# First head's rotary turn as a permutation product, with two buffers and a new order of groups

### Which function is being tuned?

```python
def rope_partial(x, cos, sin):          # x: (..., 64), 16 of the 64 are turned
    half = ROPE_DIM // 2                # ROPE_DIM = 16
    x1 = x[..., :half]
    x2 = x[..., half:ROPE_DIM]
    rest = x[..., ROPE_DIM:]
    return jnp.concatenate([x1 * cos - x2 * sin, x2 * cos + x1 * sin, rest], axis=-1)

q, k, v = jnp.split(h @ w_in, 3, axis=-1)
q = rope_partial(q.reshape(B, T, H, 2, dh), cos, sin) * (dh ** -0.5)
k = rope_partial(k.reshape(B, T, H, 2, dh), cos, sin)
```

### What does the change do?

For the first head alone (h = 0) the rows are exchanged by a matmul with a 128 x 128 permutation matrix that is zero outside the 16 rows of each half (`permb`, loaded with the constants), into PSUM bank 6 or 7 (`pe_turn`). VectorE multiplies that bank with the sines (`dve_sin_part`), and GpSimd only adds (`pool_rotate_sum_0`). `qn`, `t1` and `t2` have two buffers each for this head. The groups come in the order 0, 4, 1, 5, 2, 6, 3, 7; six of them stand ahead of the v tiles and the last two between v tiles 11 and 12. SyncE moves no rows for this head. The other seven heads keep their way. Left out below: the list of semaphore names (`art` and `asn` are new) and a wait's index in `sp_rotate`, which becomes `(1, 0)`.

```diff
@@ -206,8 +206,18 @@
 
 
 FILL = att_fill()
-HEAD_0 = [("pa", g) for g in range(3)] + [("v", t) for t in range(8)] + [("pa", g) for g in range(3, 8)] + [
-    ("v", t) for t in range(8, 16)]
+GROUPS_0 = 0, 4, 1, 5, 2, 6, 3, 7
+HEAD_0 = [("pa", 0)] + [item for a, b in zip(GROUPS_0[:5], GROUPS_0[1:6]) for item in (("pa", b), ("rot", a))] + [
+    ("v", 0), ("rot", 6)] + [("v", t) for t in range(1, 12)] + [("pa", 3), ("pa", 7), ("rot", 3), ("v", 12), ("rot", 7)] + [
+    ("v", t) for t in range(13, 16)]
+
+
+def before_0(g, back):
+
+    at = GROUPS_0.index(g) - back
+    return GROUPS_0[at] if at >= 0 else None
+
+
 NALL = len(FILL) + 3
 O_LAST = {p: max(s for s, parts in enumerate(FILL) for part in parts for item in part if item[:2] == ("o", p))
           for p in range(4)}
@@ -226,7 +236,7 @@
 
 
 def pa_bank(h, g):
-    return 6 if h else g % 2
+    return 6 if h else GROUPS_0.index(g) % 2
 
 
 def v_bank(p, tt):
@@ -691,6 +701,14 @@
         ins.then_inc(*T.done("apa", h, g))
 
 
+def pe_turn(pe, T, B, free, g):
+
+    b = 6 + GROUPS_0.index(g) % 2
+    claim(pe, T, free, b, "asn", g)
+    pe.wait_ge(*T.need("aqn", 0, g))
+    pe.matmul(B.PS[b], B.permb, B.qn0[GROUPS_0.index(g) % 2], start=True, stop=True).then_inc(*T.done("art", g))
+
+
 def pe_v_group(pe, T, B, free, p, tt):
     blk = BIDX[("att", p)]
     wt = B.wsl[SLOT[blk]]
@@ -784,6 +802,8 @@
         if kind == "pa":
             pe_qk_group(pe, T, B, free, 0, n, 0)
             pe_qk_group(pe, T, B, free, 0, n, 1)
+        elif kind == "rot":
+            pe_turn(pe, T, B, free, n)
         else:
             pe_v_group(pe, T, B, free, 0, n)
     for b in range(6):
@@ -1056,13 +1076,18 @@
 def act_qn(act, T, B, h, g):
 
     act.wait_ge(*T.need("apa", h, g))
-    if (h, g) != (0, 0):
-        act.wait_ge(B.rotsem, 64 * (8 * h + g))
+    if h == 0:
+        if before_0(g, 2) is not None:
+            act.wait_ge(*T.need("art", before_0(g, 2)))
+        act.activation(B.qn0[GROUPS_0.index(g) % 2], B.PS[pa_bank(h, g)], AF.Copy).then_inc(*T.done("aqn", h, g))
+        return
+    if (h, g) != (1, 0):
+        act.wait_ge(B.rotsem, 64 * (8 * h - 8 + g))
     act.activation(B.qn, B.PS[pa_bank(h, g)], AF.Copy).then_inc(*T.done("aqn", h, g))
 
 
 def act_att(act, T, B):
-    for g in range(8):
+    for g in GROUPS_0:
         act_qn(act, T, B, 0, g)
     for s in range(NALL):
         if s < NSTEP:
@@ -1389,9 +1414,24 @@
 
 def dve_cos_part(dve, T, B, h, g):
     dve.wait_ge(*T.need("aqn", h, g))
-    if (h, g) != (0, 0):
-        dve.wait_ge(*(T.need("aqk", h, g - 1) if g else T.need("aqk", h - 1, 7)))
+    if h == 0:
+        if before_0(g, 2) is not None:
+            dve.wait_ge(*T.need("aqk", 0, before_0(g, 2)))
+        dve.tensor_tensor(B.t10[GROUPS_0.index(g) % 2], B.PS[pa_bank(h, g)], B.C_[:, ts_(g % 4)], ALU.mult).then_inc(
+            *T.done("at1", h, g))
+        return
+    dve.wait_ge(*(T.need("aqk", h, g - 1) if g else T.need("aqk", h - 1, 7)))
     dve.tensor_tensor(B.t1, B.PS[pa_bank(h, g)], B.C_[:, ts_(g % 4)], ALU.mult).then_inc(*T.done("at1", h, g))
+
+
+def dve_sin_part(dve, T, B, g):
+    dve.wait_ge(*T.need("art", g))
+    if before_0(g, 2) is not None:
+        dve.wait_ge(*T.need("aqk", 0, before_0(g, 2)))
+    else:
+        dve.wait_ge(*T.need("w2", 0, 3, 3, 7))
+    at = GROUPS_0.index(g) % 2
+    dve.tensor_tensor(B.t20[at], B.PS[6 + at], B.S_[:, ts_(g % 4)], ALU.mult).then_inc(*T.done("asn", g))
 
 
 def dve_v(dve, T, B, p, tt):
@@ -1415,12 +1455,14 @@
 
 def dve_att(dve, T, B):
     gate = B.modv[:, 48 + 16:48 + 24]
-    dve.wait_ge(*T.need("h", 2, 3, 7))
+    dve.wait_ge(*T.need("w2", 0, 3, 3, 7))
     dve.memset(B.qp, 0.0).then_inc(*T.done("qpz"))
     dve.wait_ge(*T.need("rope", 3, 1))
     for kind, n in HEAD_0:
         if kind == "pa":
             dve_cos_part(dve, T, B, 0, n)
+        elif kind == "rot":
+            dve_sin_part(dve, T, B, n)
         else:
             dve_v(dve, T, B, 0, n)
     for s in range(1, NALL):
@@ -1507,9 +1549,17 @@
             pool.dma_start(out=B.wsl[SLOT[i]], in_=B.wblk_d[i]).then_inc(B.wsem[SLOT[i]], 16)
 
 
+def pool_rotate_sum_0(pool, T, B, g):
+    pool.wait_ge(*T.need("asn", g))
+    pool.wait_ge(*T.need("at1", 0, g))
+    at = GROUPS_0.index(g) % 2
+    pool.tensor_tensor((B.q_ if g < 4 else B.k_)[0][:, ts_(g % 4)], B.t10[at], B.t20[at], ALU.add).then_inc(
+        *T.done("aqk", 0, g))
+
+
 def pool_rotate_sum(pool, T, B, h, g):
 
-    pool.wait_ge(B.rotsem, 64 * (8 * h + g + 1))
+    pool.wait_ge(B.rotsem, 64 * (8 * h - 8 + g + 1))
     pool.tensor_tensor(B.t2, B.qp, B.S_[:, ts_(g % 4)], ALU.mult).then_inc(*T.done("at2", h, g))
     pool.wait_ge(*T.need("at2", h, g))
     pool.wait_ge(*T.need("at1", h, g))
@@ -1549,9 +1599,8 @@
     pool_weights(pool, T, B, m0 + 2, m0 + 3)
     pool_squares(pool, T, B, 1, LEAD[1][2:4])
     pool_weights(pool, T, B, m0 + 3, a0 + 2)
-    pool.wait_ge(*T.need("qpz"))
-    for g in range(8):
-        pool_rotate_sum(pool, T, B, 0, g)
+    for g in GROUPS_0:
+        pool_rotate_sum_0(pool, T, B, g)
     for s in range(2, NALL):
         for p in range(2):
             if s == O_LAST[p] + 2:
...
@@ -1592,8 +1641,6 @@
 
 
 def sp_att(sp, T, B):
-    for g in range(8):
-        sp_rotate(sp, T, B, 0, g)
     for s in range(NALL):
         for item in fill_at(s - 2):
             if item[0] == "pa" and item[3] == 1:
@@ -1761,6 +1808,9 @@
         B.c_ln = Uf(o, 512); o += 1024
         B.qp = Ub(o, 512); o += 512
         assert o <= UEND + 8192
+        B.qn0 = B.qn, B.c_sq
+        B.t10 = B.t1, B.c_o[0]
+        B.t20 = B.t2, B.c_o[1]
         B.lrow = U[0:1, 27648:28160].bitcast(F32)
         B.lsum = B.lamv[0:1, 2:8]
 
@@ -1858,6 +1908,9 @@
     tri = (np.arange(128)[None, :] >= np.arange(128)[:, None]).astype(f)
     cst[:, 128:256] = tri
     cst[:, 256:384] = tri * f(-1.0 / 16.0)
+    for p in range(128):
+        if p % 64 < 16:
+            cst[p ^ 8, 384 + p] = 1.0
     return dict(wblk=blocks, sm=sm, rw=rw, wa=wa, wa2=wa2, cst=cst)
 

```

More of the change, by code:

```diff
@@ L68 @@
     "lam", "lexp", "lamps", "rng", "rope",
-    "apa", "aqn", "qpz", "acl", "alg", "at1", "at2", "aqk", "av", "avc", "as", "ape", "apv", "asum", "acp", "arl", "anrm",
+    "art", "asn", "apa", "aqn", "qpz", "acl", "alg", "at1", "at2", "aqk", "av", "avc", "as", "ape", "apv", "asum", "acp", "arl", "anrm",
     "ad", "asq", "ass", "aln", "arstd", "aoT", "ao", "xa",
```

### Where does the old version spend its time?

How to read it: one execution, slowest core, us unless ns; L and a number is a source line. 1 busy time by engine, 2 the same in 40 slices (tenths; PEclk the granted TensorE clock), 3 DMA queues, 4 the chain that set the end, 5 groups by cost and what they waited for, 6 DMA issues and landing times.

```text
span 2133.1 us, 35473 instructions; the slowest of 8 cores (2118.4 to 2133.1 us)
## 1 busy us (share of the span) xinstructions
PE 1922.8 (90%) x11354; PEld 918.7 (43%) x11354; DVE 970.4 (45%) x1481; ACT 898.7 (42%) x1456; POOL 363.2 (17%) x324
## 2 busy tenths in 40 slices
PE   1789999789999999977899989989976999999997
PEld 0344555334444444434454444444432344444443
DVE  0345454575344343451334534624526744444446
ACT  0366555443121302452665665655665511111133
POOL 0320000330000000003433423333424300000000
PEclk7699999899999999988999999999988999999999
DMA  9702233424243442400111131131131422222004
GB/s 182 169 16 41 40 64 57 80 40 74 52 73 59 80 79 40 79 3 5 40 29 24 37 65 30 35 63 34 30 72 26 80 40 40 40 40 40 1 1 158
DMA packets 40674, 115.14 MB, mean 54 GB/s; under 512 B 7425, under 2 KB 26114, under 8 KB 36018
## 3 DMA queue, kind: packets, MB, share of 16 engines
q0 software_dynamic: 6080, 75.50, 20.8%
q1 hardware_dynamic: 34418, 37.37, 6.6%
HBM read 161.07 MB, written 8.39 MB: 79 GB/s over the span
## 4 chain that ended last, share of the span: by engine, by line
PE 76%; DVE 5%; issue 5%; DMA 4%; ACT 4%; SPq 2%; another core or an unknown queue 2%; POOL 2%; DVEq 0%; ACTq 0%; POOLq 0%
PE ps L448 21%; PE ps L430 20%; PE ps L688 4%; PE ps L739 4%; PE ps L604 3%; PE ps L754 3%; PE ps L534 3%; PE ps L700 3%; PE ps L716 3%; PE ps L777 3%; PE ps L557 3%; DVE U L1179 2%; PE ps L317 2%; DMA U<-U 2%
## 5 line engine op out<-in xcount | busy, mean ns | idle before, releaser
L430 PE MATMUL ps<-hTs,wsl 128*128 128x512 bf16 x1792 | 393.7, 380 | 9.8 <-DVE U L1200 7.2
L894 ACT ACTIVATE U<-ps 128x512 f32<-128x512 f32 x256 | 152.7, 596 | 482.9 <-PE ps L430 482.0
L448 PE MATMUL ps<-U 128*128 128x512 bf16 x1536 | 344.2, 379 | 0.0
L1212 DVE SCALAR_TENSOR_TENSOR xTs<-ps,modv,xTs 128x512 f32<-128x512 f32 x256 | 192.1, 751 | 234.7 <-PE ps L448 234.7
L1200 DVE SCALAR_TENSOR_TENSOR U<-ps,U 128x512 bf16<-128x512 f32 x256 | 177.0, 691 | 243.5 <-ACT U L894 243.1
L430 PEld LDWEIGHTS ps<-hTs,wsl 128*128 128x128 bf16 x1792 | 175.6, 98 | 224.2 <-issue 16.2
L1074 ACT ACTIVATE U<-ps 128x1024 bf16<-128x1024 f32 x224 | 226.7, 1021 | 58.8 <-PE ps L754 47.6
L448 PEld LDWEIGHTS ps<-U 128*128 128x128 bf16 x1536 | 149.2, 98 | 180.9 <-issue 2.6
L739 PE MATMUL ps<-U 128*128 128x256 bf16 (+1 forms) x1152 | 172.5, 274 | 12.0 <-DVE U L1433 11.5
L688 PE MATMUL ps<-hTs,wsl 128*128 128x512 bf16 x512 | 135.8, 393 | 15.1 <-DVE U L1394 14.9
L1412 DVE SCALAR_TENSOR_TENSOR xTs<-ps,modv,xTs 128x512 f32<-128x512 f32 x128 | 94.4, 749 | 102.7 <-PE ps L777 101.9
(11 more groups left out here) (134 smaller groups left out, 2128.9 us busy)
## 6 DMA issues: line engine op xcount, KB each, us to landing
wsl<-wblk POOLq DMA_DIRECT2D x27, 2048.0 KB, 16.5
U<-wblk POOLq DMA_DIRECT2D x8, 2048.0 KB, 15.9
U<-U SPq DMA_DIRECT2D x256, 64.0 KB, 2.0
xTs<-xT SPq DMA_DIRECT2D x4, 2048.0 KB, 21.6
outT<-xTs SPq DMA_DIRECT2D x32, 256.0 KB, 2.4
U<-U SPq DMA_DIRECT2D x256, 8.0 KB
hTs<-wblk POOLq DMA_DIRECT2D x1, 2048.0 KB, 33.5
U<-pos SPq DMA_DIRECT2D x4, 256.0 KB, 8.7
```

The source lines that it names most:

```text
L430: ins = pe.matmul(B.PS[b], w1[:, k * 1024 + j * 128:k * 1024 + (j + 1) * 128], B.hT[:, k, ts_(tb)], start=(k == 0), stop=(k == 7))
L448: ins = pe.matmul(B.PS[b], w2[:, j * 1024 + dch * 128:j * 1024 + (dch + 1) * 128], B.hid[:, j, ts_(tb)], start=(j == 0), stop=(j == 7))
L894: act.activation(B.msq[j % 2], B.PS[b], AF.Square).then_inc(*T.done("msq", l, g, tb, j))
L1212: dve.scalar_tensor_tensor(B.xT[:, dch, ts_(tb)], B.PS[b], gate[:, dch:dch + 1], B.xT[:, dch, ts_(tb)], ALU.mult, ALU.add).then_inc(*T.don ...
```

### How long did it take before?

| | |
|---|---|
| median of 3 runs | 2133.78 us (2132.3 to 2309.02) |
| the profiled execution's own time | 2134.17 us |
| its span on the slowest core (core 0) | 2133.1 us |
| spans of the 8 cores | 2118.4 to 2133.1 us |
| mean granted TensorE clock, by core | 0.958 to 0.963 |
| busy, share of the span: TensorE matmuls | 1922.8 us, 90% |
| VectorE | 970.4 us, 45% |
| ScalarE | 898.7 us, 42% |
| GpSimd | 363.2 us, 17% |

### What was predicted before the run?

The prediction took a serial exchange to hold up TensorE before the first score. From 947.04 us, 27.2 us of work, 2.8 for low clock and about 1 put that score near 978, 21 us earlier: 2113 us, range 2106 to 2122.

### Faster or slower?

Run time went down by 0.94%.

The kernel after took 2112.28 and 2113.15 us, the kernel before 2132.3 to 2133.78 us: a ratio of 0.9906, 95% interval 0.9877 to 0.9934, so 20 us less, under 2%. The profiled execution has a span of 2112.1 us on its slowest core, read on core 0 again, and a mean granted clock of 0.963 to 0.967 on the eight cores.

What follows compares the result with a forecast made beforehand.

Steps and rivals of the forecast that it cites:

- first stall: TensorE's 8.52 us wait before its third q/k group, predicted to stay because its end hangs on ScalarE, busy with the norm.
- The place and the kind of bound: First q/k group to first score, 64.2 us: TensorE, busy 38.5 us, is neither full nor the limit.
- serial exchange: First head's q/k turns: ScalarE copy, DMA of 16 rows, GpSimd multiply and add, before single buffers may be reused.
- The ring itself: First head's turn: copy, DMA, GpSimd multiply and add, then VectorE; GpSimd waits 2.52 us for the DMA in one turn.
- The sum after the stall: From 947.04 us to the first score: 27.2 us of work, 2.8 us for low clock, about 1 us at the end.
- the end: Just before the first score: about 1 us for the last sum and eviction.
- The low-clock term: After the stall the clock is low, so the third group and the next 32 matmuls take 2.8 us more.
- The other side: Waits before short products keep TensorE at the lower clock: about 54 us of work, first score near 1001, end at 2136 us.
- All that follows shifts by as much: After the first score everything is chained to TensorE and should shift by the same 21 us.

### Why was the prediction right?

**The main cause.** Before, the eight turns of the first head's q and k went one after the other through single buffers, 5.14 us from one to the next in five of the seven steps, and TensorE stood idle for 25.7 of the 64.2 us between its first q/k group and the first score; 8.5 us of that is a first stall that the change leaves. Either of two parts of the change undoes that by itself. The product alone (one buffer, old order) cut the turn to 2.87 us and the stretch to 45.2 us; two buffers alone, with the rows still moved by DMA, let two turns overlap and cut it to 45.5 us. Both together give 43.4, with the new order 42.8 us. So the two are nearly substitutes: 18.9 and 18.6 us alone, 20.7 together.

**The place and the kind of bound: right.** The prediction said that TensorE was held up by a serial exchange, with 25.7 us of idle time in the stretch, of which the first stall would stay. 16.1 us of idle time went, and 5.2 us of busy time, because the granted clock of the stretch rose from 0.76 to 0.88.

**The ring itself: told too wide.** The prediction had GpSimd's sum and VectorE's multiply in the serial exchange. The chain of waits of the kernel before shows a smaller ring: GpSimd's multiply (1.16 us), four moves issued in turn (2.0 us to the fourth), the landing (1.78 us), and the multiply again, 5.14 us in all with the handoffs. Sum and multiply by cosines run beside it and only pass its pace on to TensorE. The ring holds because there is one buffer that the moves write.

**The first stall stays: right.** From the first q/k group to TensorE's third it is 12.13 us in both kernels (934.91 to 947.04 before, 932.84 to 944.97 after). In both, ScalarE is still scaling the last token block for 10.5 of these us. So the 8.52 us that TensorE stood before its third group, which the prediction names beside the exchange, were never the exchange's.

**The sum after the stall: right.** Expected were 27.2 us of work, 2.8 us for the low clock and 1 us for the end, 31 us; measured were 30.75 us, of which TensorE was busy 29.09. The low-clock term is in the rows: the third group took 3.57 instead of 1.8 us, a product 0.63 instead of 0.38, the fourth group 2.72 instead of 1.89, which is 2.85 us. The granted clock was 0.50 from 944.97 to 948.40 us, which is 1.2 GHz, and 1.00, which is 2.4 GHz, from 951.50 to 975.70; just before, TensorE had stood 7.52 us, done one product and stood 0.42 us more. The Trainium skill, page "TensorE: Matmul & The Clock Gate", section "HAM oscillation — how this bites in real kernels", describes that waits between bursts of matmuls can leave the engine at the lower of these two clocks when it resumes; the trace agrees.

Part of the closeness is luck. The three terms of work as written (six groups, sixteen v tiles, eight products) add up to 27.4 us, not 27.2, and one of the eight products ran ahead of this stretch. Measured were 26.2 us of work (29.09 less 2.85), and 1.66 us of waits where 1 us was expected, so a miss of 1.0 us and one of 0.7 us pull opposite ways. And the first score stood at 975.72 us, not at 978: 2.07 us of that is only that the stretch began earlier on this core, at 932.84 instead of 934.91 us, and its start differs by as much among the cores of one execution (930.4 to 934.9 us in the kernel before).

**The other side: did not come.** The prediction's way to no gain, an end at 2136 us, was that waits before the short products keep TensorE at the lower clock throughout. The products waited 0.35 us at most after the first, and the clock was 1.00 from 951.50 on.

**All that follows shifts by as much: right to about 1 us.** From the first score to the end the median of the eight cores is 1133.1 us before and 1134.4 after, and the cores differ by 14 us and 8 us. A small piece given back is told below.

**What the prediction did not say: which part does it.** It put the gain on the product and the buffers together and gave the new order a share ("with the other groups and v tiles between"). Alone, the order left the stretch at 64.0 us instead of 64.1 and the kernel at 1.002 (0.9975 to 1.0065) of the time before. With two buffers it made the stretch 1.5 us longer when rows were moved by DMA (47.0 against 45.5 us) and 0.6 us shorter with the product (42.8 against 43.4 us).

### What carries over to other kernels?

Find the ring before choosing the cure: follow one turn in the chain of waits from an operation to its next instance, and name the buffer that closes it. A slow step in a ring through one buffer can be made shorter or be overlapped by a second buffer, and either may take nearly all of the gain; where the second buffer is cheap, try it ahead of a new way of computing. Rearranging the order of the work around an unchanged ring brought nothing here.

### What did the runs show of the hardware?

**Issuing four small moves in turn cost as much as a landing.** In one turn of the kernel before, SyncE took 0.62 us for each of three issues in a row and began the fourth 2.0 us after the first; the last rows had landed 1.78 us later. The Trainium skill, page "DMA: Bandwidth & Descriptors", section "Issuing engines are not separate DMA queues", calls the time to initiate a DMA "usually small relative to the DMA itself"; for these moves of 8 rows of 1 KB it was 0.62 us against 1.78, about a third. The same page of the Trainium skill, section "Anatomy of one DMA — SWDGE (gpsimd) path", gives a fixed cost of about 2.0 us for a DMA issued by GpSimd; the 1.78 us here, issued by SyncE, lies near it.

**The clock fell once more right after the first score.** The kernel after, from the first score on, TensorE alone (busy time, granted clock, DMA):

```profile
975.72:977.72 2.00, 0.96 (x13) 1.00 0.03 8
977.72:981.02 3.30, 3.30 (x16) 0.50 0.00 0
```

On all eight cores of the kernel after the granted clock was 0.50 to 0.53 for these 3.3 us; on all eight cores of the kernel before it was 1.00 there. An estimate from these figures: at half the clock 3.3 us hold 1.65 us of work at the full one, so some 1.6 us of the gain is given back. Just before, TensorE had stood 1.12 us for the last sum and 1.04 us for ScalarE after; in the kernel before it stood 0.78 and 1.05 us in the same places. The longer wait by itself is not the reason: in the kernel with the product and the new order but one buffer, TensorE stood 1.21 and 1.05 us there, and the clock stayed at 1.00 on all eight cores. And with waits of 0.78 and 1.05 us it did fall, to 0.53 to 0.60 for the same 3.3 us, on two cores of the kernel with the product alone and on three of the kernel with two buffers alone. What makes it fall stays open.
